# One Gelu over both halves of the gating tile, its statistics on VectorE and its inverse root on GpSimd, in a hybrid encoder layer

**Profiler page.** How to read it: one execution, slowest core, us unless ns; L and a number is a source line. 1 busy time by engine, 2 the same in 40 slices (tenths; PEclk the granted TensorE clock), 3 DMA queues, 4 the chain that set the end, 5 groups by cost and what they waited for, 6 DMA issues and landing times.

```text
span 1270.8 us, 17196 instructions; the slowest of 8 cores (1255.5 to 1270.8 us)
## 1 busy us (share of the span) xinstructions
PE 1116.5 (88%) x5372; PEld 486.8 (38%) x5372; DVE 504.0 (40%) x760; ACT 631.8 (50%) x960; POOL 135.3 (11%) x127
## 2 busy tenths in 40 slices
PE   4578898788776788778999999999999999999997
PEld 1133443433222222234444444444444444444443
DVE  5898544444524366663343348550210020020012
ACT  5897755556645556653222237884146116415610
POOL 0489710000000000001101100000000000000000
PEclk9999998999979789898999999999999999999999
DMA  8449766555566556449966625664144125314301
GB/s 237 147 101 197 134 162 119 135 125 140 125 155 180 147 125 156 85 142 179 164 88 79 104 78 204 238 219 141 67 149 154 62 81 184 100 67 162 121 17 50
DMA packets 110626, 169.00 MB, mean 133 GB/s; under 512 B 23142, under 2 KB 72520, under 8 KB 109260
## 3 DMA queue, kind: packets, MB, share of 16 engines
q1 hardware_dynamic: 61948, 132.25, 31.7%
q0 software_dynamic: 48592, 35.66, 20.5%
HBM read 159.49 MB, written 54.53 MB: 168 GB/s over the span
## 4 chain that ended last, share of the span: by engine, by line
PE 69%; ACT 8%; DVE 8%; issue 7%; DMA 6%; SPq 1%; DVEq 0%; ACTq 0%; POOL 0%; POOLq 0%
PE ps L877 17%; PE ps L862 17%; PE ps L624 6%; DVE arena L1190 5%; PE ps L825 4%; PE ps L829 4%; PE ps L840 2%; PE ps L735 2%; ACT arena L1031 2%; PE ps L736 2%; PE ps L815 2%; PE ps L819 2%; ACT arena L906 2%; DMA arena<-w_in 2%; DVE arena L1187 1%
## 5 line engine op out<-in xcount | busy, mean ns | idle before, releaser
L862 PE MATMUL ps<-arena 128*128 128x512 bf16 x1024 | 225.4, 380 | 3.0 <-ACT arena L1140 1.9
L877 PE MATMUL ps<-arena 128*128 128x512 bf16 x1024 | 221.7, 380 | 0.0
L1187 DVE TENSOR_TENSOR arena<-ps,arena 128x1024 bf16<-128x1024 f32 (+1 forms) x128 | 122.5, 957 | 200.9 <-ACT arena L906 106.1
L906 ACT ACTIVATE arena<-ps 128x512 bf16<-128x512 f32 (+1 forms) x208 | 124.1, 597 | 142.6 <-PE ps L825 92.3
L1199 DVE RECIPROCAL stats<-stats 128x1 f32<-128x1 f32 (+2 forms) x58 | 9.4, 161 | 394.2 <-ACT stats L906 394.2
L877 PEld LDWEIGHTS ps<-arena 128*128 128x128 bf16 x1024 | 100.1, 98 | 120.9
L862 PEld LDWEIGHTS ps<-arena 128*128 128x128 bf16 x1024 | 99.3, 98 | 122.1 <-issue 4.9
L909 ACT ACTIVATE tabj<-ps 128x1024 bf16<-128x1024 f32 x32 | 32.7, 1023 | 211.0 <-PE ps L877 198.4
L624 PE MATMUL ps<-arena 128*128 128x512 bf16 x384 | 97.4, 402 | 10.4 <-DVE arena L1190 6.4
L906 ACT ACTIVATE ps<-ps 128x512 f32<-128x512 f32 x128 | 74.7, 584 | 47.3 <-PE ps L862 46.9
L473 POOL TENSOR_TENSOR arena<-arena 128x512 f32<-128x512 f32 x64 | 88.0, 1374 | 54.6 <-ACT arena L906 48.0
(11 more groups left out here) (137 smaller groups left out, 1330.8 us busy)
## 6 DMA issues: line engine op xcount, KB each, us to landing
arena<-wff_bf_scratch SPq DMA_DIRECT2D x64, 512.0 KB, 3.4
arena<-x SPq DMA_DIRECT2D x32, 512.0 KB, 15.3
dk<-arena SPq DMA_DIRECT2D x32, 256.0 KB, 4.2
wff_bf_scratch<-w_ff POOLq DMA_DIRECT2D x16, 512.0 KB, 8.0
arena<-dk SPq DMA_DIRECT2D x32, 256.0 KB, 5.6
dz<-arena SPq DMA_DIRECT2D x32, 256.0 KB, 2.4
arena<-dz SPq DMA_DIRECT2D x32, 256.0 KB, 4.2
bd<-arena SPq DMA_DIRECT2D x32, 256.0 KB, 2.8
```

The lines of the kernel that those rows point to most:

```text
L862: m = pe.matmul(psb(ff1_bank(tb, f)), w1b[n % 3][:, k, (f % 2) * 128:(f % 2) * 128 + 128], hnT[:, k, tb * 512:(tb + 1) * 512], start=(k == ...
L877: m = pe.matmul(psb(2 * s + half), fT[:, f, q * 128:(q + 1) * 128], wff2[:, f, half * 512:(half + 1) * 512], start=(f == 0), stop=(f == 31))
L906: return ac.activation(out=o, in_=in_, func=func, bias=bias, scale=scale)
L1187: return ve.tensor_tensor(out=o, in0=a, in1=b, op=op)
```

**Old kernel.**

- time, median of 3 runs (lowest to highest): 1312.37 us (1261.16 to 1345.31)
- the profiled execution, time: 1272.38 us
- the profiled execution, span of the slowest core (all cores): 1270.8 us (1255.5 to 1270.8)
- busy in the span: TensorE, ScalarE, VectorE, GpSimd: 88%, 50%, 40%, 11%
- chain of work that ended last: TensorE, ScalarE, VectorE, issue, DMA: 69%, 8%, 8%, 7%, 6%
- MLP matmuls (L862 and L877), busy: 225.4 and 221.7 us
- first result; second loop; second result, by the trace: about 372 to 423; 423 to 536; 536 to 580 us

**Reference program.**

```python
def rmsnorm(x, g):
    xf = x.astype(jnp.float32)
    r = xf * lax.rsqrt(jnp.mean(xf * xf, axis=-1, keepdims=True) + EPS)
    return (r * g.astype(jnp.float32)).astype(x.dtype)

def layernorm(x, g):
    xf = x.astype(jnp.float32)
    mu = jnp.mean(xf, axis=-1, keepdims=True)
    var = jnp.mean(jnp.square(xf - mu), axis=-1, keepdims=True)
    return ((xf - mu) * lax.rsqrt(var + EPS) * g.astype(jnp.float32)).astype(x.dtype)

def spatial_gating(z, v_gain, w_s, b_s):          # z: (8, 2048, 1024)
    u, v = jnp.split(z, 2, axis=-1)               # 512 channels each
    v = layernorm(v, v_gain)
    bsz, L, _ = v.shape
    vc = v.reshape(bsz, L // CHUNK, CHUNK, A_GROUPS, A_GROUP_DIM)   # 128-token chunks, 8 groups of 64
    s = jnp.einsum('gts,bcsgd->bctgd', w_s, vc) + b_s.T[None, None, :, :, None]
    return u * s.reshape(bsz, L, A_WIDTH)

def reference(...):
    h = x                                         # (8, 2048, 1024)
    xn = rmsnorm(h, g_pre_mix)
    p = jnp.einsum('bld,dc->blc', xn, w_in)       # 1024 -> 4608
    p_a, p_b, p_g = p[..., :1024], p[..., 1024:2560], p[..., 2560:]
    y_a = spatial_gating(jax.nn.gelu(p_a), a_v_gain, a_w_s, a_b_s) @ w_out_a
    y_b = hyena_mixer(p_b, ...) @ w_out_b         # width-3 conv, then two FFT convolutions of length 2048
    g_a, g_b = jnp.split(jax.nn.sigmoid(p_g), 2, axis=-1)
    m = (g_a * y_a + g_b * y_b) @ w_o
    h = h + rmsnorm(m, g_post_mix)
    hn = rmsnorm(h, g_pre_ffn)
    f = jnp.square(jax.nn.relu(hn @ w_ff1)) @ w_ff2    # 1024 -> 4096 -> 1024
    return h + rmsnorm(f, g_post_ffn)
```

**Modification.** Gelu is applied once to the 1024 columns of both banks, into a ring of three pairs (before: four tiles for u, two for v). VectorE takes mean and variance of v by its batch statistics (one pass, then an aggregate) and adds the epsilon for two tiles together. GpSimd raises the two variances to the power -0.5. The sums, the Square and the Sqrt on ScalarE, and the negated mean and the reciprocal on VectorE, are gone. GpSimd's eight powers stand between its issues of transfers.

```diff
--- before.py
+++ after.py
@@ -25,7 +25,8 @@
 NROWP = 6144
 
 
-S_SS1, S_MA_SUM, S_MA_NM, S_MA_VAR, S_M, S_H, S_F, S_FB1, S_FB2, S_F16 = 0, 32, 48, 64, 80, 96, 112, 128, 129, 130
+
+S_SS1, S_MV, S_BN, S_PW, S_M, S_H, S_F, S_FB1, S_FB2, S_F16 = 0, 32, 64, 76, 80, 96, 112, 128, 129, 130
 
 
 
@@ -197,12 +198,11 @@
         y_aT = view(112 * KB, [128, 4, L], BF16)
         wbU = view(64 * KB, [128, 8, 512], BF16)
         wbV = view(72 * KB, [128, 8, 512], BF16)
-        gu = ring(128, 4, [128, 512], F32)
-        gv = ring(136, 2, [128, 512], F32)
+
+        guv = ring(128, 3, [128, 1024], F32)
         wsT = view(200 * KB, [128, 8, 128], BF16)
         vnb = ring(140, 4, [128, 512], BF16)
         ya = ring(144, 3, [128, 512], BF16)
-        junkA = view(147 * KB, [128, 512], BF16)
 
         mergedT = view(148 * KB, [128, 8, L], BF16)
         woa, wob = ring(80, 2, [128, 4, D], BF16)
@@ -247,8 +247,8 @@
         lp_ea, lp_eb = sem("lp_ea"), sem("lp_eb")
         iv_p, iv_w, zo_t, zo_cp = map(sem, ("iv_p", "iv_w", "zo_t", "zo_cp"))
         gate_ld = sem("gate_ld")
-        a_p, a_gu, a_gv, a_nm, a_var, a_vn, a_vnb, a_sp, a_y, a_t, a_cp = map(
-            sem, ("a_p", "a_gu", "a_gv", "a_nm", "a_var", "a_vn", "a_vnb", "a_sp", "a_y", "a_t", "a_cp"))
+        a_p, a_pw, a_gv, a_bn, a_var, a_vn, a_vnb, a_sp, a_y, a_t, a_cp = map(
+            sem, ("a_p", "a_pw", "a_gv", "a_bn", "a_var", "a_vn", "a_vnb", "a_sp", "a_y", "a_t", "a_cp"))
         wout_ld, wo_ld, gains_ld = map(sem, ("wout_ld", "wo_ld", "gains_ld"))
         wg_ld = sems("wg_ld", 2)
         g_ya, g_yb, g_pa, g_pb, g_sa, g_sb, g_m1, g_m2, g_m = map(
@@ -459,6 +459,14 @@
                     c0 = 2560 + ab * 1024 + j * 128
                     pl.dma_start(out=wg[j % 2][:, :, ab, :], in_=w_in_v[:, :, c0:c0 + 128]).then_inc(wg_ld[j % 2], 16)
 
+            def gate_root(j):
+
+                two = stats[:, S_MV + 4 * j + 1:S_MV + 4 * j + 4:2]
+                pl.wait_ge(n_sd, j + 3)
+                pl.tensor_tensor(out=two, in0=two, in1=stats[:, S_PW:S_PW + 2], op=ALU.pow).then_inc(n_rs, 1)
+
+            pl.wait_ge(consts, 1)
+            pl.memset(stats[:, S_PW:S_PW + 2], -0.5).then_inc(a_pw, 1)
 
             pl.wait_ge(small_ld, 80)
             for w, lo in ((WH, 0), (WH, 64), (WL, 64)):
@@ -506,19 +514,26 @@
             for n in range(2):
                 pl.wait_ge(iv_w, 2 + 8 * n)
                 convert_ff1(10 + n, 11 + n)
+                pl.wait_ge(a_pw, 1)
+                gate_root(n)
             pl.wait_ge(iv_w, 16)
             pl.wait_ge(lp_b, 34)
             pl.dma_start(out=woa, in_=w_out_a.rearrange("(k p) c -> p k c", p=128)).then_inc(wout_ld, 16)
+            gate_root(2)
             pl.wait_ge(lp_b, 40)
             convert_ff1(12, 13)
+            gate_root(3)
             pl.wait_ge(lp_b, 46)
             pl.dma_start(out=wob, in_=w_out_b.rearrange("(k p) c -> p k c", p=128)).then_inc(wout_ld, 16)
             wait_stores(pl, stA_st, 64)
+            gate_root(4)
             pl.wait_ge(lp_b, 52)
             convert_ff1(13, 14)
             pl.wait_ge(lp_b, 58)
             load_wg(0)
             convert_ff1(14, 15)
+            for j in range(5, 8):
+                gate_root(j)
             pl.wait_ge(iv_p, 29)
             load_wg(1)
             pl.wait_ge(a_y, 8 * NT)
@@ -1049,18 +1064,9 @@
                         hy_copy(16 + 2 * (g // 8) + g % 8 // 2)
 
             def gate_in(i):
-                b = i % 4
                 ac.wait_ge(a_p, i + 1)
-                wait_past(ac, a_y, 8 * (i - 3))
-                act(gu[b], psb(5), AF.Gelu_apprx_tanh).then_inc(a_gu, 1)
-                wait_past(ac, a_vnb, i - 1)
-                wait_past(ac, a_var, i - 1)
-                act_sum(gv[i % 2], psb(6), AF.Gelu_apprx_tanh, stc(S_MA_SUM + i)).then_inc(a_gv, 1)
-
-            def gate_var(i):
-                ac.wait_ge(a_nm, i + 1)
-                wait_past(ac, a_var, i)
-                act_sum(junkA, gv[i % 2], AF.Square, stc(S_MA_VAR + i), stc(S_MA_NM + i)).then_inc(a_var, 1)
+                wait_past(ac, a_y, 8 * (i - 2))
+                act(guv[i % 3], psp(5), AF.Gelu_apprx_tanh).then_inc(a_gv, 1)
 
             def gate_copy(i):
                 ac.wait_ge(a_t, i + 1)
@@ -1070,12 +1076,6 @@
                 j, s = t // 8, t % 8
                 if s in (2, 6) and j < 8:
                     gate_in(2 * j + s // 4)
-                elif s == 7 and j < 8:
-                    gate_var(2 * j)
-                    gate_var(2 * j + 1)
-                    two = stats[:, S_MA_VAR + 2 * j:S_MA_VAR + 2 * j + 2]
-                    ac.wait_ge(a_var, 2 * j + 2)
-                    act(two, two, AF.Sqrt, 1.0 / 512.0, epsT[:, 0:1]).then_inc(n_sd, 1)
                 elif s == 5 and 1 <= j < 9:
                     gate_copy(2 * j - 2)
                 elif s == 1 and 2 <= j:
@@ -1384,32 +1384,39 @@
                     if g < 24 and g % 4 >= 2:
                         hy_unit(18 + g // 4, g % 4 - 2)
 
-            def gate_nm(i):
+            def gate_stats(i):
+                bn = stats[:, S_BN + 6 * (i % 2):S_BN + 6 * (i % 2) + 6]
                 ve.wait_ge(a_gv, i + 1)
-                ts(stc(S_MA_NM + i), stc(S_MA_SUM + i), -1.0 / 512.0, None, ALU.mult, None).then_inc(a_nm, 1)
+                wait_past(ve, a_var, i - 1)
+                ve.bn_stats(out=bn, in_=guv[i % 3][:, 512:1024]).then_inc(a_bn, 1)
+                ve.wait_ge(a_bn, i + 1)
+                ve.bn_aggr(out=stats[:, S_MV + 2 * i:S_MV + 2 * i + 2], in_=bn).then_inc(a_var, 1)
+                if i % 2 == 1:
+                    two = stats[:, S_MV + 2 * i - 1:S_MV + 2 * i + 2:2]
+                    ve.wait_ge(a_var, i + 1)
+                    ts(two, two, EPS, None, ALU.add, None).then_inc(n_sd, 1)
 
             def gate_in(i):
+                v = guv[i % 3][:, 512:1024]
                 ve.wait_ge(n_rs, i // 2 + 3)
-                ts(gv[i % 2], gv[i % 2], stc(S_MA_NM + i), stc(S_MA_VAR + i), ALU.add, ALU.mult).then_inc(a_vn, 1)
+                ts(v, v, stc(S_MV + 2 * i), stc(S_MV + 2 * i + 1), ALU.subtract, ALU.mult).then_inc(a_vn, 1)
                 ve.wait_ge(a_vn, i + 1)
                 wait_past(ve, a_sp, i - 3)
-                tt(vnb[i % 4], gv[i % 2], gainRow, ALU.mult).then_inc(a_vnb, 1)
+                tt(vnb[i % 4], v, gainRow, ALU.mult).then_inc(a_vnb, 1)
 
             def gate_out(i):
                 ve.wait_ge(a_sp, i + 1)
-                ve.wait_ge(a_gu, i + 1)
                 wait_past(ve, a_t, i - 2)
                 for g in range(8):
                     c = slice(g * 64, (g + 1) * 64)
-                    stt(ya[i % 3][:, c], PS[:, 7, c], cpc(C_BST + g), gu[i % 4][:, c], ALU.add, ALU.mult
+                    stt(ya[i % 3][:, c], PS[:, 7, c], cpc(C_BST + g), guv[i % 3][:, c], ALU.add, ALU.mult
                         ).then_inc(a_y, 1)
 
             def gate_slot(t):
                 j, s = t // 8, t % 8
                 if s in (3, 7) and j < 8:
-                    gate_nm(2 * j + s // 4)
+                    gate_stats(2 * j + s // 4)
                 if s == 0 and 1 <= j < 9:
-                    inverse_root(stats[:, S_MA_VAR + 2 * j - 2:S_MA_VAR + 2 * j], (n_sd, j + 2), n_rs)
                     gate_in(2 * j - 2)
                 elif s == 1 and 1 <= j < 9:
                     gate_in(2 * j - 1)
```

**Effect.** Change in run time: -0.71%.

The changed kernel takes 1261.37 us (median of 21 runs) beside 1268.70 us for the kernel before on the same chips (21 runs); the ratio is 0.9929, 95% interval 0.9912 to 0.9947, so it is about 9 us or 0.7% faster. In some executions the cores of one die run at a lower clock and the program takes up to 13% longer; the ratio leaves those out, while these two medians and the 1312.37 us shown before the prediction contain them.

A forecast was written before the change was run, and what follows sets the result against it. TensorE alternates with a chain of ScalarE copy, VectorE product and inverse. About 12 us in the loop plus 6 us in the result stages, 18 to 20 us off 1272.4 us, gave 1253 us, range 1232 to 1290.

The forecast's parts named there:

- 12 us in the second loop: Second frequency loop with gating tiles: net gain of 2.5 to 3 us per period over 4.25 periods, about 12 us.
- 6 us in the two result stages: First and second result, holding half the tiles: about 6 us more, the first shortened by waits for transfers.
- net of 2.5 to 3 us per period: Second loop: waits and possible clock gain from ScalarE's removed work, less VectorE's charge, claimed as 2.5 to 3 us per period.
- The removal: Gating work off ScalarE, some 4.7 us per period, of which the path gives back say 2 us per period.
- The clock: TensorE's granted clock, 0.91: if fewer gaps raise it, another 1 to 2 us per period.
- The step that failed: VectorE gets about 1.5 us more work per period; it has room, so only 0.5 us per period was charged.
- The power on GpSimd: Almost empty GpSimd, behind one product and the gating output: the power should be hidden.
- the rival of the prediction: VectorE late with products where pairs are normalised, 5 us in each of eight pairs: about 1300 us; slower given 0.08.

**Why the direction was right and the size half of the forecast.**

**The main cause.** The kernel got 0.7% faster because the Sqrt left ScalarE and with it two table loads of 1.28 us for each pair of gating tiles. With that part of the change alone the kernel took 1249.5 us, a ratio to the kernel before of 0.983 (0.980 to 0.987); with an unused Sqrt then put back at the old place it took 1265.93 us, ratio 0.9985 (0.9957 to 1.0013). The full change reached only 0.9929 (0.9912 to 0.9947) because the batch statistics were put ahead of the gating output in VectorE's order; with these two exchanged it took 1250.48 us, ratio 0.984 (0.981 to 0.987).

**What was forecast.** The prediction took 18 to 20 us off; it was about 9 us. It had 12 us in the second loop, where 10.2 us were found, and 6 us in the two result stages, where about 1 us net was found, of which the part in the first is within its spread over cores. Its net of 2.5 to 3 us per period was added up too narrowly: its own terms (2 us of waits, 1 to 2 us of clock, less 0.5 us) give 2.5 to 3.5, or 11 to 15 us for the loop.

**The removal was sized well.** It was counted as 2 us of waits per period (eight steps of the loop, two gating tiles) and 1 to 2 us from a better clock, 13 to 17 us over the loop's 4.25 periods, before a charge for VectorE. With the root alone moved the kernel gained 1.7%, about 21 us by the ratio: 16.3 us in the loop and 3.3 us in the result stages by the trace. TensorE's waits behind ScalarE's copy and eviction fell from 11.8 to 3.6 us in the loop, or 1.9 us per period. The clock, which was named as a possible addition, carries nearly half: TensorE's busy time fell from 98.2 to 91.4 us, or 1.6 us per period, as the mean clock rose from 0.91 to 0.95. That it would rise with fewer gaps was assumed, and it does not hold core by core: one core of the kernel before was at 0.96 with the same waits as the one at 0.87.

**The step that failed** was "It has room, 35.6 of 58 us busy, but two steps get fuller, so I charge 0.5 us" per period. The work was estimated correctly: 1.5 us per period were forecast, and VectorE's busy time in the loop rose by 6.9 us, 1.6 us per period (0.68 us for one batch statistic, 0.18 for its aggregate, 0.17 for the addition). But room on average says nothing on who waits behind the new work. The statistics stand in the same two slots of a period as the gating output, and ahead of it; TensorE's transpose waits for that output and the loop's inverse stands behind the transpose. This made a new wait of up to 1.3 us at nine places, 9.2 us in the loop. Exchanging the two operations, with the same work on VectorE, took the loop from 114.1 to 109.2 us (some 3 us of the wait only moved to VectorE's eviction) and the second result from 37.0 to 34.5 us. The loop with the root alone moved took 108.0 us. The true charge was therefore 5 to 6 us in the loop and about 2.5 in the second result, where 2 us had been set for the loop.

**The 6 us for the result stages** were scaled from the loop without reading them. With the root alone moved each of the two gained about 1.6 us, half of the forecast; the full change lost that again in the second.

**The power on GpSimd** was forecast to be hidden, and is: 0.71 us each, beside VectorE's 1.63 us of output; VectorE waits for it once in the whole trace, for 0.2 us. So the rival of the prediction, statistics above 1 us and a slow power that hold VectorE up where a pair is normalised, didn't come about (a statistic took 0.68 us). Its price was added up wrongly as well: 5 us in each of eight pairs on 1272.4 us is 1312 us and not 1300.

**What the other parts of the change bring.** One Gelu in place of two, the ring of pairs, and statistics on VectorE in place of sums and Squares take another 7 us of work from ScalarE in the loop (62.4 to 55.0 us) and give VectorE 8 (72 to 80). Once the gating output stands first they bring nothing measurable: a ratio of 0.984 with them and 0.983 without.

**The price of a table switch depends on what stands beside it.** An unused Sqrt, with its two loads per pair of gating tiles, was put back into three kernels and cost the second loop:

| where it was put back | second loop without and with, us | cost |
|---|---|---|
| behind the two Squares (root alone moved) | 108.0, 122.9 | 14.9 |
| changed kernel, Squares gone | 114.1, 118.9 | 4.8 |
| the same, gating output first (two chips) | 109.2, 115.5 | 6.3 |

In the first row it comes on top of two Squares and the wait for a mean, all ahead of the eviction; in the others the Squares and that wait are gone. That these make the price is the likely reading but not isolated: the kernels also differ in the Gelus, the sums and VectorE's work. In all three rows about half of the price or more is clock: TensorE's busy time for the same matmuls rose by 7.1, 3.1 and 4.2 us. The Trainium skill ("ScalarE: Activation LUTs", section "Table sets: the hidden batching unit") gives the rule to batch activations by table set and not by function. This case agrees: Gelu and Sqrt alternated, and ending that alone gave 1.7%. The same page (section "What ACT_TABLE_LOAD costs") puts a switch at 1283 ns for the load and about 1380 ns more for a drain. The load agrees with the trace (1283 ns mean of 17), but the drain isn't seen here: in the kernel before a copy ends at 481.19 us, the load starts at 481.20 us and the Gelu at 482.50 us, 1.3 us in all.

```profile
480.18 1.01 ACT L1031 COPY arena<-ps 128x1024 f32<-128x1024 f32 x1 [0.27 <-PE ps L688]
481.20 1.28 ACT L906 ACT_TABLE_LOAD   x1
482.50 0.60 ACT L906 ACTIVATE arena<-ps 128x512 f32<-128x512 f32 x1
```

**What stays open.** The clock goes with the switches, but not strictly. In the loop of the three kernels without them none of the 24 cores had a mean clock below 0.925; of the 32 cores of the four kernels with them 25 had. Seven kept 0.93 to 0.96, one of them in the kernel before, with the same waits behind ScalarE as the slowest core, whose clock was 0.87. What tips the clock on one core and not on the other was not isolated. Nor was the first result cut apart, where the cores differ by 10 us in one execution.

**What to carry to other kernels.**

Before work is moved to an engine "with room", look at what stands behind it in that engine's order in the same step, and put the new work behind whatever another engine is about to wait for; with the statistics behind the output the kernel was 0.9% faster than with the same work ahead of it. Price a removed operation together with its neighbours: the two table switches behind two Squares, all ahead of an eviction, cost two to three times as much as in the kernels without the Squares. When a change has several parts, time the smallest alone, because it may carry all the gain.

**What the runs showed of the hardware that I had not expected.**

The largest part of the full change's gain in the loop is clock and not idle time: 7.3 us of 10.2 us is TensorE's busy time for the same matmuls, although its waits behind ScalarE within a period were short (1.2 us at most). The wait of the transpose for VectorE's gating output, 1.3 us nine times, did no such harm: the mean clock of the loop was 0.95 with it and without it. And the clock of one and the same kernel differs between cores of one execution: in the loop of the kernel before it was 0.87 on core 2 and 0.96 on core 4, which took 129.3 and 119.5 us.
